# Identity products in four idle stretches of TensorE, and GpSimd's flag branches ahead of its wait for stores, in one encoder layer step

**Profile.** How to read it: one execution, slowest core, us unless ns; L and a number is a source line. 1 busy time by engine, 2 the same in 40 slices (tenths; PEclk the granted TensorE clock), 3 DMA queues, 4 the chain that set the end, 5 groups by cost and what they waited for, 6 DMA issues and landing times.

```text
span 805.5 us, 13271 instructions
## 1 busy us (share of the span) xinstructions
PE 732.9 (91%) x5221; PEld 633.5 (79%) x5221; DVE 557.4 (69%) x1027; ACT 391.7 (49%) x651; POOL 39.8 (5%) x39
## 2 busy tenths in 40 slices
PE   5999999999999999888899999999648999999783
PEld 5989999999999999766678989988536777776531
DVE  3244967788751886899774366474886999998637
ACT  4347762458426333334545631310326888887502
POOL 0000000000000000000000000000010000100064
PEclk8999999999999999999999999999859999999977
DMA  8332222130331424215020594570667999999573
GB/s 232 113 112 65 63 83 59 50 124 11 89 128 58 157 79 139 91 66 164 15 69 31 210 337 128 126 256 26 239 235 219 363 382 371 388 366 379 178 235 118
DMA packets 95407, 131.96 MB, mean 164 GB/s; under 512 B 10672, under 2 KB 77232, under 8 KB 95344
## 3 DMA queue, kind: packets, MB, share of 16 engines
q1 hardware_dynamic: 87632, 106.98, 40.0%
q0 software_dynamic: 3360, 12.06, 4.7%
q10 hardware_dynamic: 4352, 12.06, 3.8%
HBM read 111.13 MB, written 19.81 MB: 163 GB/s over the span
## 4 chain that ended last, share of the span: by engine, by line
PE 65%; DVE 14%; DMA 7%; ACT 7%; issue 6%; SPq 1%; POOL 0%; ACTq 0%; DVEq 0%; POOLq 0%
PE pp L827 26%; PE pw L1169 10%; PE pp L1025 5%; PE pp L1192 4%; PE pp L807 3%; PE pw L885 2%; DMA wgu<-in_w_up_dram 2%; ACT w_hi L1261 2%; DVE w_lo L1714 2%; DMA xtok<-in_x_prompt_dram 1%; PE pw L994 1%; PE pp L1155 1%; DVE Lm L1903 1%; PE pw L1060 1%; PE pw L1233 1%
## 5 line engine op out<-in xcount | busy, mean ns | idle before, releaser
L827 PE MATMUL pp<-x_hi,w_hi 128*128 128x288 f32 (+1 forms) x608 | 187.8, 309 | 2.6 <-DVE w_lo L1714 1.2
L827 PE MATMUL pp<-x_lo,w_hi 128*128 128x288 f32 (+1 forms) x608 | 179.5, 295 | 0.0
L827 PE MATMUL pp<-x_hi,w_lo 128*128 128x288 f32 (+1 forms) x608 | 179.3, 295 | 0.0
L827 PEld LDWEIGHTS pp<-x_hi,w_hi 128*128 128x128 f32 (+1 forms) x608 | 114.9, 189 | 10.4 <-issue 7.4
L827 PEld LDWEIGHTS pp<-x_lo,w_hi 128*128 128x128 f32 (+1 forms) x608 | 113.8, 187 | 0.2
L827 PEld LDWEIGHTS pp<-x_hi,w_lo 128*128 128x128 f32 (+1 forms) x608 | 113.7, 187 | 0.0
L1714 DVE TENSOR_TENSOR w_lo<-w_raw,w_hi 128x2048 fp32r<-128x2048 f32 (+1 forms) x30 | 67.1, 2236 | 42.4 <-ACT w_hi L1261 42.2
L2156 DVE TENSOR_TENSOR glo<-wgu,ghi 128x1024 fp32r<-128x1024 f32 x64 | 76.7, 1220 | 4.1 <-ACT ghi L1537 4.0
L1537 ACT ACTIVATE ghi<-wgu 128x1024 fp32r<-128x1024 f32 x64 | 65.6, 1055 | 3.8 <-DMA wgu<-in_w_up_dram 3.8
L1261 ACT ACTIVATE w_hi<-w_raw 128x2048 fp32r<-128x2048 f32 (+1 forms) x30 | 56.0, 1865 | 5.1 <-ACT gring L1297 4.1
L1169 PE MATMUL pw<-ghi,xTh 128*112 128x512 f32 x128 | 52.2, 408 | 6.4 <-issue 6.4
(11 more groups left out here) (339 smaller groups left out, 1594.9 us busy)
## 6 DMA issues: line engine op xcount, KB each, us to landing
w_raw<-in_w_in_dram SPq DMA_DIRECT2D x23, 1024.0 KB, 5.8
wgu<-in_w_gate_dram SPq DMA_DIRECT2D x16, 1024.0 KB, 12.9
wgu<-in_w_up_dram SPq DMA_DIRECT2D x16, 1024.0 KB, 15.1
wd<-in_w_down_dram SPq DMA_DIRECT2D x16, 1024.0 KB, 14.4
ys_d<-ysb ACTq DMA_DIRECT2D x16, 448.0 KB, 6.6
gates_d<-gring ACTq DMA_DIRECT2D x16, 288.0 KB, 2.1
w_raw<-in_w_out_dram SPq DMA_DIRECT2D x4, 1024.0 KB, 6.5
gates_early<-gates_d SPq DMA_DIRECT2D x4, 576.0 KB, 4.3
```

The source lines that it names most:

```text
L827: mm = pe.matmul(pp[0:wide, b, 0:HT], lw, rx, start=(k == 0 and y == 0), stop=(k == last and y == 2))
```

**Starting point.**

| what | value |
|---|---|
| median of 3 runs | 813.16 us (805.5 to 815.58) |
| the profiled execution's own time, and its span | 807.45 us, 805.5 us |
| busy: TensorE, VectorE, ScalarE, GpSimd | 732.9, 557.4, 391.7, 39.8 us |
| mean granted TensorE clock over the span | 0.964 |
| granted clock at 6.0 to 10.6, 13.7 to 18.8 us | 1.00, 0.50 |
| granted clock at 575.7 to 579.0, 584 to 587, 600.4 to 604, 604 to 608 us | 0.58, 0.50, 0.57, 1.00 |
| granted clock at 764.3 to 768, 768 to 773.2, 777 to 781.5, 781.5 to 786 us | 0.59, 1.00, 0.55, 1.00 |

**Computes.**

```python
def token_mixer(x, w_in, lb, hg_norm_w, w_br_hg, w_br_att, w_out, hg_state, past_k, past_v, past_ki):
    (hq, hf, hi, hg, aq, ak, av, iq, ik, iw, g_hg, g_att) = split_in(jnp.einsum('btd,dc->btc', x, w_in))
    ...
    merged = jax.nn.sigmoid(g_hg) * br_hg + jax.nn.sigmoid(g_att) * br_att
    out = jnp.einsum('btd,de->bte', merged, w_out)
    return out, k_a, v_a, ik, S.astype(x.dtype)

def hier_moe(x, w_rg, b_rg, w_re, b_re, w_gate, w_up, w_down):
    ...
    for g in range(N_GROUPS):
        h = jax.nn.silu(jnp.einsum('nd,edf->nef', xt, w_gate[g])) * jnp.einsum('nd,edf->nef', xt, w_up[g])
        y = y + jnp.einsum('nef,efd->nd', h * combine[:, g, :, None].astype(h.dtype), w_down[g]).astype(F32)
    return y.astype(x.dtype).reshape(B, T, D)

x = layer_norm(DN_ALPHA * x + token_mixer(x, ...), ln1_g, ln1_b)
x = layer_norm(DN_ALPHA * x + hier_moe(x, ...), ln2_g, ln2_b)
```

**Modification.** A helper `keep_busy(bank, n)` multiplies the identity by itself `n` times into a PSUM bank that nothing reads before it is written again. It is called in four places on TensorE: 9 times before the transpose of token tile 2, 20 times after the last router product, 22 times after the last product that lists the experts' tokens, and 16 times after the last expert. On GpSimd the wait for the stores of the results is moved into `gather_results`, behind the two branches on the flag; TensorE's own wait for these stores, ahead of the residual products, is dropped (the products of the gathered results still wait for the gathers, which wait for the stores).

```diff
@@ TensorE
             pe.wait_ge(s_const, 16)
 
+            def keep_busy(bank, n):
+                for _ in range(n):
+                    pe.matmul(bank, ident[:], ident[:], start=True, stop=True)
+
             def transpose_x(i):
@@
             for i in range(NT):
+                if i == 2:
+                    keep_busy(pw[:, 0, 0:P], 9)
                 transpose_x(i)
@@
             turn_x1(4)
             router(4)
+            keep_busy(pw[:, 0, 0:P], 20)
             ranks(1)
             slot_tokens(0)
             slot_tokens(1)
+            keep_busy(pw[:, 0, 0:P], 22)
@@
             expert_down(NX - 1)
+            keep_busy(pw[:, 0, 0:P], 16)
             over = pe.value_load(flag[0:1, 0:1], min_val=0, max_val=1)
             with pe.If(over > 0):
@@
             pe.wait_ge(s_dg, NT)
             pe.wait_ge(m_yc, NX)
-
-            pe.wait_ge(m_ys[1], 16 * NX // 2)
             for i in range(1, NT):
                 residual(i)
@@ GpSimd
-            for j in range(2):
-                pool.wait_ge(m_ys[j], 16 * NX // 2)
-            pool.wait_ge(s_dest, 1)
-
             def gather_results(rows):
+                for j in range(2):
+                    pool.wait_ge(m_ys[j], 16 * NX // 2)
+                pool.wait_ge(s_dest, 1)
                 for i in range(NT):
```

**After the run.** New time over old: 0.9947, so faster.

The kernel went from a median of 811.74 us to one of 807.02 us, over 20 runs each; the ratio is 0.9947, with a 95% interval of 0.9931 to 0.9963. That is 4.3 us (0.0053 of 811.74), or 3.0 to 5.6 us. The execution that was traced took 805.85 us.

The account below looks back on a forecast made before the run. TensorE at full clock was taken to bound most of the span, where the change does nothing. Gains of 1.2 (start), 1.6 (middle) and 4 us (end) summed to 6.8 us, giving 806 us, between 799 and 813 us.

Parts of the forecast that it names:

- The end: the gathers: Between the result stores and the gathers: GpSimd's 2.66 us of issue falls away, part of the end's 4 us.
- The end: the clock: Last 16 result products: 9.06 us become about 6.9 us at full clock, VectorE having slack; part of the end's 4 us.
- The middle: Expert 0: burst of 22 warms the clock, transposes lose 0.8 us, 24 products 1.47 us; carried through weight loads, 1.6 us.
- the burst of 20 saves little: At the ranks, which wait 5.78 us for VectorE: the path is VectorE's, so this burst saves little by itself.
- The start: Tile 3's transposes and 48 products: full clock saves up to 2.5 us, VectorE's low weight parts hold some back; 1.2 us counted.
- the rival: Ranks and expert 0: bursts of 20 and 22 at half clock delay them some 6 us, giving 817 us; no separate chance.

**Why the prediction was right in its direction, and wrong in what the bursts bring.**

The forecast was 806 us, a gain of 6.8 us from three terms: 1.2 us at the start, 1.6 us in the middle, 4 us at the end. Measured were 807.02 us and a gain of 4.3 us (3.0 to 5.6 us). The main cause that the runs could trace to a place is GpSimd's branches on the flag, which now run while it would wait for the stores anyway: with only the waits moved and no burst, the kernel took 808.44 us against 810.31, ratio 0.9978 (0.9959 to 0.9997), or 1.8 us. The four bursts alone brought about as much, 808.17 us against 810.31, ratio 0.9975 (0.9956 to 0.9995), or 2.0 us, but only some 0.7 us of that was found in a stage. That 806 us comes so near is in part luck: the gain was put 2.5 us too high, and the 813.16 us that it started from, a median of three runs, lie 1.4 us above the median of twenty.

**The end: the gathers.** The prediction took the 2.66 us of issue between the stores and the gathers as gone. In four traces with the branches moved the first gather starts 4.91 to 4.94 us after the last copy of a result began, in four without 7.18 to 7.53 us: 2.47 us sooner on average. Of these, 1.93 us reach the end (42.04 to 40.11 us on average), and 2.4 us in the one trace that has no burst of 16 ahead (39.61 us). This step was right.

**The end: the clock.** The step that failed most was that the 16 products of the results, 9.06 us before, should take about 6.9 us at full clock, if the burst of 16 and the residual products left no long gap, and that VectorE had slack behind them. They took 9.94 us. The burst did its work on the residual products, which ran at full clock, but nothing waits for these; the results wait for the gathers. The timeline of the kernel after, TensorE alone, shows the gap:

```profile
764.51 3.70 PE L1235 MATMUL pw<-xr,ident 128*128 128x512 f32 x8 [0.68 <-DVE xr L2265]
...
768.05 3.74 PE L1235 MATMUL pp<-xr,ident 128*128 128x512 f32 x8
...
775.04 9.94 PE L1244 MATMUL pw<-yg,dg 128*128 128x512 f32 x16 [3.25 <-DMA yg<-ys_d,dest]
```

TensorE sat idle for 3.25 us after the residual products, and the granted clock was 0.50 from 775 to 780.5 us. In all eight traces the first of these products ran at half clock, behind gaps of 1.88 us (the moved waits alone) to 5.60 us (the bursts alone). With the bursts but with the waits where they were, the end took 42.07 us, exactly as in the kernel before: the burst of 16 gave nothing there.

VectorE had no slack to speak of either. From the first gather to VectorE's end the five traces in which the 16 products took 8.50 to 9.06 us have 34.57 to 34.70 us, whichever they took. The three in which they took 9.28 to 9.94 us have 35.11 to 35.46 us, and these are the three kernels that have both the burst of 16 and the moved branches. So the burst, if anything, cost 0.4 to 0.9 us there; these are single traces, and no run leaves out the burst of 16 alone. What products of 6.9 us would bring, no run shows. In all, the end's term was 1.9 us in place of 4.

**The middle.** The step was that the burst of 22 would warm the clock for expert 0 and that 1.6 us would carry through the weights' stream. With the bursts of 20 and 22 alone the kernel took 809.91 us against 809.98, ratio 1.0008 (0.9985 to 1.0031): nothing to be seen. (With the rest of the change in place, leaving these two out gave 807.56 us, ratio 0.9968 against 0.9947, and these intervals overlap.) The burst does shorten expert 0's transposes (0.93 us in the kernel after, 1.75 to 1.77 us in the traces without it). But it ends about 1.2 us after the tokens can have landed, an estimate: from GpSimd's first gather of tokens to the first transpose it is 5.83 us in the kernel after, and 4.34 to 4.89 us in the four traces without the two bursts. And the clock doesn't last. TensorE then waits 2.25 us for the parts of the tokens, and falls to half clock inside the very products that the burst was to help, as the timeline of the kernel after shows:

```profile
598.64 0.46 PE L1179 MATMUL pw<-ghi,xTh 128*112 128x512 f32 x1 [2.25 <-issue]
...
599.40 0.40 PE L1179 MATMUL pw<-ghi,xTh 128*112 128x512 f32 x1
599.64 0.45 PE L1179 MATMUL pw<-ghi,xTl 128*112 128x512 f32 x1
599.88 0.63 PE L1179 MATMUL pw<-glo,xTh 128*112 128x512 f32 x1
```

The other length of the stage from the router to expert 2, 45 us and not 47.8, came up twice without the bursts and once with them. With 12 products for 22 the transposes started 1.25 us sooner after the last slot list, and expert 0's products took 8.43 us in place of 7.36: the same time comes back elsewhere. That the burst of 20 saves little, because VectorE's chain of small steps holds the ranks, was right.

**The start.** Of up to 2.5 us, 1.2 us were counted; the four traces with the burst of 9 have 17.67 us on average from the first transposes to the streamed products, the four without 18.34 us, 0.7 us less. The reason was as given: in the kernel after TensorE waits 1.49 us for the low parts of the weights that VectorE makes. Only the size was off, and the traces without the burst differ among themselves by 1.1 us.

**The sum and the rival.** By stages the traces give 0.7 + 0 + 1.9 = 2.6 us, less than the measured 4.3 us, and below its interval. The two halves timed by themselves give 1.8 and 2.0 us, 3.8 us in all, which the interval holds. What the bursts bring beyond the start's 0.7 us, if anything, was not found in a stage: their own interval, 0.4 to 3.6 us, leaves it open, and single traces of the same code differ by up to 3 us between expert 2 and the last copy alone. The strongest way to a slower kernel was that the bursts run at half clock, hold up the ranks and expert 0 and cost 6 us. It was real only in part. In the kernel after the 20 products took 6.02 us and ended as the ranks fell due: their first product began at 582.56 us, 0.05 us after VectorE's step, as in the kernel before. The 22 took 7.47 us at a mean granted clock of 0.67. Their delay was paid back only in part by the quicker transposes: expert 0's first product started 25.5 to 25.8 us after the last router products began in the three traces with the burst of 22, and 24.5 to 25.4 us in the four without these bursts.

**What to carry to other kernels.**

Before an idle engine is kept busy for its clock's sake, look at who ends the wait behind it and at the next gap: a burst pays only for work that stands on the chain, and only if the clock holds over the pauses in between. The mean granted clock is no measure of the gain between two kernels: the bursts of 20 and 22 alone raised its median from 0.960 to 0.9685, and no change of the time was to be seen. Branches between a wait and the DMA that it releases are on the chain; where the wait allows it, put them ahead of it, where here they cost nothing that the chain shows.

**What the runs showed of the hardware.**

The granted clock can fall after TensorE has already taken up its work again, and not always: after a pause of 2.25 us the products of expert 0 ran at half clock from the sixth on in the kernel after, and not at all in the kernel with the bursts of 20 and 22 alone. The same code gave expert 1's 24 products 5.80 us in two executions and 7.23 us in a third. The Trainium skill, in "TensorE: Matmul & The Clock Gate", Part 1, says that the window in which the clock's monitor counts activity runs freely and isn't started anew by a kernel, so that the place of a change varies from run to run; these traces agree that it varies, and can't show why. For comparisons it means that one trace of each kernel says little about a change of a few us: two traced executions of the same kernel before were 1.8 us apart, and both several us under its median.

With the flag's branches in between, GpSimd took 2.46 to 2.66 us of issue, beside 0.6 us of smaller pieces, from the last store's landing to its first gather, and 0.80 us in all without them. The Trainium skill, in "Advanced Engine Details and Errata", Control Flow Timing, gives some 51 ns to a plain branch and 108 ns to a compare-and-branch. Two of each would be some 0.3 us, an estimate from that page, against the 2.4 us that fell away here, so the two differ and the measurement decides. What the rest of that time is isn't shown. But in all four traces with the branches behind the wait, one packet of a queue that loads instructions (q14) is moved inside this time, at 765 to 766 us in the kernel before; in the four with the branches ahead none is, and the kernel after has one at 726 to 728 us, soon after GpSimd's last gather of tokens, a place where the kernel before has none. So a load of instructions behind the branch is a likely part of it.

An identity product in float32, 128 by 128, is two instructions on TensorE: the 32 of the burst of 16 took 3.73 us at full clock, 0.23 us a product.
